# The first four dense dot products placed behind the last key scores, two U blocks split in the residual's place, and GpSimd's first low parts and V's first high parts moved

### What is the reference?

```python
q = (h @ peer_wq).reshape(b, t, PEER_HEADS, PEER_DQ)
s1 = einsum('bthd,hkd->bthk', q[..., :half], keys[0]); s2 = ...
v1, i1 = lax.top_k(s1, 16); v2, i2 = lax.top_k(s2, 16)
cand = v1[..., :, None] + v2[..., None, :]
top_s, pos = lax.top_k(cand.reshape(..., 256), 16)
eidx = i1 * 128 + i2 at pos;  gates = softmax(top_s)
act = gelu(einsum('td,ted->te', x, u_tab[eidx])) * gates
y = einsum('te,ted->td', act, v_tab[eidx])
```

### What does the change do?

Dot products 2 and 3 of group 0 move from among the gate units to behind dot products 0 and 1, ahead of the turning of the pairs. U blocks 0 and 1 are loaded earlier, into the place of the residual (already stored), and split there; blocks 2 and 3 use the usual place. ScalarE's high parts of blocks 0 and 1 come before the last head's queries, those of the others and of group 1's first block behind its scores; GpSimd's low part of that block moves from the end of the gate stage to before its gate copies. V's first two high parts come ahead of the last two kept units, and the four GELUs ahead of the gate stage. In the first block GpSimd's two early pairs of low parts wait for the normed attention of the last head, and the waits for the stores move from ScalarE's end to the next block's SP list. The diff is cut to its core: the helpers `u_block`, `u_high` and `dense_dots` take their tiles from `u_place` just as `u_low` does, and the turned pairs go to banks 2 to 4 of PSUM where they went to 5 to 7.

```diff
@@ scalar and GpSimd, end of the mixer block
                     last_stage_b(H - 1)
-                    act.wait_ge(ml_stored, 16 * H + 1)
-                    act.wait_ge(at_stored, 16 * H + 1)
-                    act.wait_ge(s_astore, 16 * H + 1)
...
-                    pool.wait_ge(dve_pn, 4 * H)
+                    pool.wait_ge(dve_an, H)
                     pool.sem_inc(s_passed)
                     for u in range(LOW_EARLY):
                         mix_low(pool, u)
...
@@ helpers
+        FR = over("FR", "x1", [P, GROUP, KT, P])
+        FL = over("FL", "x1", [P, GROUP, KT, P], f32r)
+        FH = over("FH", "x1", [P, GROUP, KT, P], f32r, skip=4 * GROUP * KT * P)
+
+        def u_place(m, j):
+
+            return (FR, FL, FH) if isinstance(m, int) and m == 0 and j < GROUP else (UR, UL, UH)
...
         def u_low(eng, m, j):
+            raw, low, high = u_place(m, j)
             eng.wait_ge(s_uh, SUPER * m + j + 1)
-            eng.tensor_tensor(UL[:, j % 2, :, :], UR[:, j % 2, :, :], UH[:, j % 2, :, :].bitcast(f32), ALU.subtract).then_inc(s_ul, 1)
+            eng.tensor_tensor(low[:, j % 2, :, :], raw[:, j % 2, :, :], high[:, j % 2, :, :].bitcast(f32), ALU.subtract).then_inc(s_ul, 1)
...
@@ sync, second block
+                    sp.wait_ge(ml_stored, 16 * H + 1)
+                    sp.wait_ge(at_stored, 16 * H + 1)
                     mix_rows(sp, 1, H - 1, H)
...
+                    sp.wait_ge(s_astore, 16 * H + 1)
                     sp.dma_start(rowR[:], rows).then_inc(s_ld3, 16)
...
+                    sp.wait_ge(s_spill, 16 * LT)
+                    u_block(sp, 0, 0); u_block(sp, 0, 1)
                     sp.wait_ge(s_qpe, 2 * PH)
                     sp.wait_ge(s_xl, 1)
-                    u_block(sp, 0, 0); u_block(sp, 0, 1)
-                    def u_next(j):
-                        sp.wait_ge(s_pa, j + 1)
-                        u_block(sp, (j + 2) // SUPER, (j + 2) % SUPER)
-
-                    u_next(0); u_next(1)
+                    for j in range(GROUP):
+                        sp.wait_ge(s_uh, j + 1)
+                        u_block(sp, 0, GROUP + j)
+                    for j in range(2):
+                        sp.wait_ge(s_pa, GROUP + j + 1)
+                        u_block(sp, 1, j)
...
-                    for r1 in (2, 4):
-                        with sp.Fori(r1 - 2, r1) as r:
-                            for s in range(2):
-                                chunk_out(r, s)
-                        u_next(r1 // 2 + 1)
-                    for s in range(2):
-                        chunk_out(GROUNDS - 1, s)
+                    with sp.Fori(0, GROUNDS) as r:
+                        for s in range(2):
+                            chunk_out(r, s)
@@ tensor
-                    dense_dots(pe, 0, 0); dense_dots(pe, 0, 1)
+                    for j in range(SUPER):
+                        dense_dots(pe, 0, j)
                     pe.wait_ge(s_pairs, 1)
...
-                    with pe.Fori(0, 2) as r:
-                        gate_tokens(r)
-                    dense_dots(pe, 0, 2)
-                    with pe.Fori(2, 4) as r:
-                        gate_tokens(r)
-                    dense_dots(pe, 0, 3)
-                    with pe.Fori(4, GROUNDS) as r:
+                    with pe.Fori(0, GROUNDS) as r:
                         gate_tokens(r)
@@ GpSimd
                     for j in range(SUPER):
                         u_low(pool, 0, j)
+                    u_low(pool, 1, 0)
                     for c in range(GCHUNKS):
...
-                    u_low(pool, 1, 0)
@@ scalar
-                    with act.Fori(1, PH) as m:
+                    with act.Fori(1, PH - 1) as m:
                         keep_queries(m); gate_exps(m - 1); keep_scores(m)
                     u_high(act, 0, 0); u_high(act, 0, 1)
+                    keep_queries(PH - 1); gate_exps(PH - 2); keep_scores(PH - 1)
+                    u_high(act, 0, 2); u_high(act, 0, 3); u_high(act, 1, 0)
                     gate_exps(PH - 1)
-                    u_high(act, 0, 2)
-                    dense_gelu(act, 0, 0); dense_gelu(act, 0, 1)
-                    u_high(act, 0, 3)
+                    for j in range(SUPER):
+                        dense_gelu(act, 0, j)
...
-                    u_high(act, 1, 0)
                     for j in range(8):
                         if j + 2 < 8:
                             weigh(GROUNDS - 1, j + 2)
-                        if j == 7:
+                        if j == 6:
                             act.wait_ge(s_xm, 16 * 3 * XSLOTS)
-                            v_high(act, 0, 0)
+                        if j >= 6:
+                            v_high(act, 0, j - 6)
                         keep_tokens(GROUNDS - 1, j)
-                    v_high(act, 0, 1)
-                    dense_gelu(act, 0, 2); dense_gelu(act, 0, 3)
```

More of the change, by code:

```diff
@@ L1265, in program @@
         s_pa, s_ge = sem("dense_dots"), sem("dense_gelu")
+        FR = over("FR", "x1", [P, GROUP, KT, P])
[3 more added lines that the diff above has]
+            return (FR, FL, FH) if isinstance(m, int) and m == 0 and j < GROUP else (UR, UL, UH)
         def u_block(sp, m, j):
-            sp.dma_start(UR[:, j % 2, :, :], peer_ut[SUPER * m + j]).then_inc(s_ut[j % 2], 16)
+            raw, low, high = u_place(m, j)
+            sp.dma_start(raw[:, j % 2, :, :], peer_ut[SUPER * m + j]).then_inc(s_ut[j % 2], 16)
         def u_high(act, m, j):
+            raw, low, high = u_place(m, j)
             act.wait_ge(s_ut[j % 2], 16 * (2 * m + j // 2) + 16)
-            act.activation(UH[:, j % 2, :, :], UR[:, j % 2, :, :], ACT.Copy).then_inc(s_uh, 1)
+            act.activation(high[:, j % 2, :, :], raw[:, j % 2, :, :], ACT.Copy).then_inc(s_uh, 1)
         def u_low(eng, m, j):
+            raw, low, high = u_place(m, j)
             eng.wait_ge(s_uh, SUPER * m + j + 1)
-            eng.tensor_tensor(UL[:, j % 2, :, :], UR[:, j % 2, :, :], UH[:, j % 2, :, :].bitcast(f32), ALU.subtract).then_inc(s_ul, 1)
+            eng.tensor_tensor(low[:, j % 2, :, :], raw[:, j % 2, :, :], high[:, j % 2, :, :].bitcast(f32), ALU.subtract).then_inc(s_ul, 1)
         VR = over("VR", "ring_place", [P, SLOTS, GROUP, CHUNK], skip=8 * GROUP * D)
@@ L1300, in dense_dots @@
             dst = PS[:, DBANK[j], 0:DTOK]
+            raw, low, high = u_place(m, j)
             for k in range(KT):
-                pe.matmul(dst, UH[:, j % 2, k, :], xh[:, k, :], start=(k == 0), stop=False)
-                pe.matmul(dst, UH[:, j % 2, k, :], xl[:, k, :], start=False, stop=False)
-                last = pe.matmul(dst, UL[:, j % 2, k, :], xh[:, k, :], start=False, stop=(k == KT - 1))
+                pe.matmul(dst, high[:, j % 2, k, :], xh[:, k, :], start=(k == 0), stop=False)
+                pe.matmul(dst, high[:, j % 2, k, :], xl[:, k, :], start=False, stop=False)
+                last = pe.matmul(dst, low[:, j % 2, k, :], xh[:, k, :], start=False, stop=(k == KT - 1))
             last.then_inc(s_pa, 1)
@@ L1497, in _ @@
                         for t in range(DT):
-                            last = pe.transpose(PS[:, 5 + q, t * P:(t + 1) * P], pairs[:, t, q, :], ident)
+                            last = pe.transpose(PS[:, 2 + q, t * P:(t + 1) * P], pairs[:, t, q, :], ident)
                     last.then_inc(s_prpe, 1)
                     pe.wait_ge(s_prev, 1)
-                    with pe.Fori(0, 2) as r:
-                        gate_tokens(r)
-                    dense_dots(pe, 0, 2)
-                    with pe.Fori(2, 4) as r:
-                        gate_tokens(r)
-                    dense_dots(pe, 0, 3)
-                    with pe.Fori(4, GROUNDS) as r:
+                    with pe.Fori(0, GROUNDS) as r:
                         gate_tokens(r)
@@ L1591, in _ @@
                     keep_scores(0)
-                    with act.Fori(1, PH) as m:
+                    with act.Fori(1, PH - 1) as m:
                         keep_queries(m); gate_exps(m - 1); keep_scores(m)
                     u_high(act, 0, 0); u_high(act, 0, 1)
+                    keep_queries(PH - 1); gate_exps(PH - 2); keep_scores(PH - 1)
+                    u_high(act, 0, 2); u_high(act, 0, 3); u_high(act, 1, 0)
                     gate_exps(PH - 1)
-                    u_high(act, 0, 2)
-                    dense_gelu(act, 0, 0); dense_gelu(act, 0, 1)
-                    u_high(act, 0, 3)
+                    for j in range(SUPER):
+                        dense_gelu(act, 0, j)
                     act.wait_ge(s_prpe, 1)
-                    act.activation(pairT[:], PS[:, 5:8, 0:DTOK], ACT.Copy).then_inc(s_prev, 1)
+                    act.activation(pairT[:], PS[:, 2:5, 0:DTOK], ACT.Copy).then_inc(s_prev, 1)
                     act.wait_ge(s_spill, 16 * LT)
```

### What does the profiler show before the change?

One profiled execution on the slowest core, in us unless ns is written; L12 is line 12 of the kernel. 1 busy time (PEld: TensorE's weight loads), 2 busy tenths in 40 slices (PEclk: granted clock), 3 DMA queues, 4 the chain that ended last, 5 costly groups with the idle time before them and its releaser, 6 DMA issues.

```text
span 3742.3 us, 58827 instructions
## 1 busy us (share of the span) xinstructions
PE 3520.8 (94%) x20872; PEld 3100.9 (83%) x20872; DVE 2870.5 (77%) x3712; ACT 1180.3 (32%) x1892; POOL 1180.4 (32%) x1002
## 2 busy tenths in 40 slices
PE   7999999999996989986799999999999999999997
PEld 3688888888884874446799999999999999999996
DVE  2555664665566324999799999999999999999998
ACT  1222322322232212116633333333333333333331
POOL 1444444444442635011132222222222223222221
PEclk9999999999997998998999999999999999999999
DMA  9443333333333523214799999999999999999996
GB/s 387 150 131 120 120 112 131 124 123 126 121 115 140 194 85 112 78 56 147 266 376 368 364 381 371 370 372 368 372 375 369 369 368 375 373 370 365 381 362 255
DMA packets 229355, 949.45 MB, mean 254 GB/s; under 512 B 21866, under 2 KB 63402, under 8 KB 153906
## 3 DMA queue, kind: packets, MB, share of 16 engines
q1 hardware_dynamic: 171682, 541.83, 39.8%
q0 software_dynamic: 55296, 402.68, 27.5%
q10 hardware_dynamic: 2320, 4.23, 0.3%
HBM read 913.92 MB, written 33.62 MB: 253 GB/s over the span
## 4 chain that ended last, share of the span: by engine, by line
DVE 19%; DVEq 18%; issue 7%; ACT 4%; PE 2%; DMA 0%; ACTq 0%; SPq 0%
DVEq L2080 17%; DVE Ub L2078 7%; DVE acc_r L2089 3%; ACT UH L1272 3%; DVE UL L1276 3%; DVE VL L1296 2%; DVE acc_x L2089 2%; DVE GB L2037 1%; DVEq L2057 1%; ACT AHa L1979 1%; ACT coef L1987 0%; ACT coef L1985 0%; DVE AL L2041 0%; DMA VR<-peer_vt 0%; PE PS L1948 0%
## 5 line engine op out<-in xcount | busy, mean ns | idle before, releaser
L1302 PE MATMUL PS<-xh,UH 128*128 128x320 f32 x2048 | 633.7, 309 | 14.2 <-POOL UL L1276 14.2
L1920 PE MATMUL PS<-AL,VH 128*128 128x320 f32 x2048 | 643.2, 314 | 0.0
L1303 PE MATMUL PS<-xl,UH 128*128 128x320 f32 x2048 | 633.9, 310 | 0.0
L1304 PE MATMUL PS<-xh,UL 128*128 128x320 f32 x2048 | 633.9, 310 | 0.0
L1872 POOL DMA_INDIRECT Vb<-peer_v,stage x192 | 238.6, 1243 | 782.4 <-DVE acc_r L2089 515.8
L390 PE MATMUL PS<-hH,WH 128*128 128x512 f32 (+1 forms) x1312 | 479.3, 365 | 2.6 <-POOL WL L842 1.7
L391 PE MATMUL PS<-hL,WH 128*128 128x512 f32 (+1 forms) x1312 | 461.0, 351 | 0.0
L392 PE MATMUL PS<-hH,WL 128*128 128x512 f32 (+1 forms) x1312 | 460.9, 351 | 0.0
L1302 PEld LDWEIGHTS PS<-xh,UH 128*128 128x128 f32 x2048 | 385.6, 188 | 14.3 <-issue 14.3
L1872 POOL DMA_INDIRECT Ub<-peer_u,stage x192 | 218.2, 1137 | 556.6 <-DVE Ub L2078 510.8
L1919 PE MATMUL PS<-AHa,VH 128*128 128x320 f32 x1024 | 326.7, 319 | 70.4 <-DVE AL L2041 53.8
(11 more groups left out here) (339 smaller groups left out, 7221.8 us busy)
## 6 DMA issues: line engine op xcount, KB each, us to landing
UR<-peer_ut SPq DMA_DIRECT2D x128, 1024.0 KB
VR<-peer_vt SPq DMA_DIRECT2D x256, 512.0 KB
AW<-wada SPq DMA_DIRECT2D x128, 512.0 KB, 3.5
WR<-wseq SPq DMA_DIRECT2D x224, 256.0 KB, 2.6
wr<-wmod SPq DMA_DIRECT2D x32, 1024.0 KB, 11.2
gates_dram<-GS SPq DMA_DIRECT2D x10, 2048.0 KB, 9.0
GB<-gates_dram SPq DMA_DIRECT2D x31, 640.0 KB
oR<-wout SPq DMA_DIRECT2D x32, 512.0 KB, 3.3
```

What stands on the lines that cost most here:

```text
L1302: pe.matmul(dst, UH[:, j % 2, k, :], xh[:, k, :], start=(k == 0), stop=False)
L1303: pe.matmul(dst, UH[:, j % 2, k, :], xl[:, k, :], start=False, stop=False)
L1304: last = pe.matmul(dst, UL[:, j % 2, k, :], xh[:, k, :], start=False, stop=(k == KT - 1))
L1920: pe.matmul(low, VH[:, slot, j, cols], AL[:, :, b, :], start=False, stop=False)
```

### How long did it take before?

| | before |
|---|---|
| median time | 3747.01 us |
| profiled execution, its own time | 3744.02 us |
| its span | 3742.3 us |
| busy PE, DVE, ACT, POOL | 94%, 77%, 32%, 32% |
| output projection's first product | at 1212.28 us |
| last key score ends, first dense dot product starts | 1659.8, 1674.0 us |
| first and last gate unit kept by ScalarE | at 1720.85 and 1830.68 us |
| first instruction of the expert block on VectorE | at 1838.80 us |

### Did it help?

About level: a run takes 0.42% less time than it did.

The changed kernel took 3732.04 us (median of five, 3730.80 to 3733.28) against 3748.93 us before (median of five, 3746.03 to 3753.15): a ratio of 0.9958, 95% interval 0.9944 to 0.9972. Its profiled execution took 3733.28 us, with a span of 3731.3 us. Times of single runs wander by some us in both kernels, so the stages are compared inside the traces.

What follows compares the result with a forecast made beforehand. The prediction took ScalarE to pace the gate stage and VectorE to bound the key stage. Gains of 8 (gate gaps), 4 (block end), 2.7 (output projection's start) and 0 (key stage), about 15 us, gave 3732 us, range 3726 to 3740.

Steps and rivals of the forecast that it cites:

- the two gaps: Gate stage: ScalarE's stalls of 3.95 and 2.22 us around dense dot products 2 and 3 go, about 8 us gained.
- The mixer's end: Start of output projection: GpSimd's low parts, about 3.5 us later, collide with nothing; TensorE starts 2.7 us sooner.
- The key stage: VectorE is the bound there; TensorE's 14 us wait for U disappears but was hidden: zero gain in all.
- the balance: Key stage: losing the last head's 4.2 us stall is offset by low parts stopping the previous head's pair sums 3 to 5 us.
- two-operand: Any stage: a VectorE instruction with two operands, issued while GpSimd runs a low part, waits until that ends (6.45 us, 5.02 us).
- The sooner block end: End of gate stage: next group's first U block leaves, so the block ends about 4 us sooner; part may not carry on.
- The feared lower clock: Gate stage: TensorE without dense work gets a lower clock, unit pitch rises 0.5 us, 40 units add 20 us: 3752 us.

### Why the total was right, and two of its terms were not

The main cause of the 0.42% is that TensorE's two dense dot products no longer stand among the gate units: ScalarE, which paces that stage, loses its two gaps, and the units take 102.01 us instead of 109.83, 7.8 us of the 12.9 that the stages give in all. With the gate stage alone put back they took 110.33 us and the kernel 3740.95 us instead of 3732.04. Not all of these 8.9 us are the gate stage's: the same edit brings back the later end of the block and the shorter first turn behind it, and gate units, block end and first turn together are 4.55 us longer in its trace (175.40 against 170.85 us). The prediction had said 8 us for the two gaps.

The mixer's end was right as well: GpSimd's low parts start behind VectorE's last normalisation, which takes 0.69 us instead of 2.82, and the output projection starts 2.97 us sooner after the last attention row (2.7 forecast). With GpSimd's early start and ScalarE's waits for the stores both put back, the stretch from that row to the projection was 17.13 us again, where the changed kernel has 14.14.

**The key stage was called zero, and gave 4 us.** The step that failed is the balance: the prediction set 3 to 5 us of new waiting in the head before the last against the 4.2 us stall of the last head. The stall went (6.45 to 2.29 us), and with it 0.96 us of a later product in the same head (1.19 to 0.23 us), which the balance left out; but the new low parts held the pair sums of the head before for 1.03 us only: the two high parts came straight behind the scores and GpSimd took 9.02 us for both low parts, so that the second was nearly over when VectorE came. TensorE's turning of the pairs starts 3.96 us sooner after the last key scores. With one low part of 4.5 us put under the last head's instructions, the gain was gone again (51.65 us for that stretch, against 47.50).

The mechanism under the mixer's end and the key stage is the same: a VectorE instruction of certain kinds that is issued while GpSimd works waits to the end of GpSimd's instruction (a product of 2048 columns took 6.45 us instead of 2.29). The Trainium skill states it in "SBUF — State Buffer", section "SBUF: two separate sides": VectorE and GpSimd share a pair of ports under a lock that whoever starts first keeps for a whole instruction, against VectorE's instructions with two SBUF inputs or in a two-port mode. The traces agree for the two-input products. A conversion with one input, which the prediction's "two-operand" left out, took 4.37 us instead of 0.23 under a low part; that it was in a two-port mode is not shown by any run here. VectorE's searches for maxima ran under GpSimd's low parts at their usual length (0.87 us for four searches of 128 columns), and so did a reduction of 2048 columns (2.29 us).

**The sooner block end was counted as 4 us, and cost 2.** The step that failed took the end of the block for the end of the wait. The block did end 4.79 us sooner after the last unit (3.90 of it from the low part, by the run that put it back), but the prediction named the wait of VectorE for the last gate store and took nothing off for it. The four row gathers now start 2.6 us after that store is issued, where before they came 7.7 us behind it, and share the DMA with it. The store lands 20 us after its issue, VectorE stands for 13.73 us, and the first turn of the expert block takes 65.51 us instead of 58.76, 6.75 us lost for the 4.79 won. With the gathers held until the store had landed, it landed in 10 us, that wait fell to 3.87 us, and the first turn took 62.03 us; with only the low part put back behind the gate copies, the first turn took 57.92 us and the kernel 3730.29 us. The Trainium skill's "DMA: Bandwidth & Descriptors", section "Queues, rings and completion order", says that each DMA engine goes round its queues packet by packet; the store's 10 us alone and 20 us beside 4 MB of gathers fit that, though no run here shows the order of the packets.

So of 8 + 4 + 2.7 + 0 the traces show 7.8 - 2 + 3 + 4, near 13 where the sum had 15: the misses of 6 and 4 us cancel in part, and 3732 us came out for partly wrong reasons. Taken off the 3747.01 us that the prediction started from, the 12.9 us of the traces give 3734 us; that the median fell on 3732.04 us is luck, as single runs of both kernels wander by more than this difference. The feared lower clock in the gate stage did not come: the granted clock is 1.00 from the first kept unit to the last (the 2.4 GHz level) in both kernels, though TensorE is less busy there (76% of the stretch, 83% before).

What stays open is where the other 4 us of the 16.9 us between the medians lie, how the mixer's 3 us divide between GpSimd's later start and the moved waits, and why single runs of some of these kernels spread more than others (the kernel with the low part under the last head from 3735 to 3749 us, the changed one within 3 us).

### What carries over to other kernels?

Put an engine's filler work where the pacing engine has nothing queued behind it, and count the gaps on the pacing engine, not the filler's length. When a barrier comes sooner, ask which transfers start sooner with it and what they will share the DMA with: here bringing 4 MB of gathers forward by 5 us doubled a store's landing, and the wait for it ate the gain. Place GpSimd's two-input work under VectorE's searches or reductions, or behind its short dependent chains, and not beside them.

### What did the hardware show beyond what was expected?

VectorE's wait for GpSimd ends with one GpSimd instruction, even where the next is queued behind it. Before the change two low parts lay back to back (11.59 us in all), and the product issued 0.77 us after the first began took 6.45 us where it needs 2.29: it waited 4.16 us and ran before the second. Even an instruction of four columns is caught: with the mixer's end put back, a scaling of four columns took 2.14 us instead of 0.17.
